# A fused transformer layer on eight cores: transfers emitted a few steps later, casts in halves, two buffers for the output projection

### Which function is being tuned?

```python
def swiglu(x, w_gate, w_up, w_down):
    return (jax.nn.silu(x @ w_gate) * (x @ w_up)) @ w_down

def causal_block_attention(q, k, v, scale, combine):
    ...
        s = jnp.where(causal, s, jnp.finfo(jnp.float32).min)
        p = jax.nn.softmax(s, axis=-1)
        w = combine(p).astype(v.dtype)
        outs.append(jnp.einsum('bhqk,bkhd->bqhd', w, vb))
    return jnp.concatenate(outs, axis=1)

def hybrid_mixer(...):
    proj = h @ w_in                                         # (B, S, 2208)
    dq, dk, dv, cq, ckv, kr = jnp.split(proj, IN_SPLITS, axis=-1)
    ...   # A: 4 heads of differential attention, RoPE on q and k
    od = causal_block_attention(dq, dk, dv, DIFF_HEAD_DIM ** -0.5,
                                lambda p: p[:, :, 0] - lam * p[:, :, 1])
    od = rmsnorm(od, diff_subln) * (1 - lam_init)
    ...   # B: 4 heads of latent attention, ranks 384 (q) and 256 (kv)
    om = causal_block_attention(qm, km, mv, MLA_QK_DIM ** -0.5, lambda p: p[:, :, 0])
    om = rmsnorm(om.reshape(B, S, MLA_WIDTH), mla_out_norm)
    return jnp.concatenate([od, om], axis=-1) @ w_out

def reference(x, c, positions, ...):
    c_act = jax.nn.silu(c)
    mod = (c_act @ w_ada[l] + b_ada[l]).reshape(B, N_MOD, D)[:, :, None, :]
    sh1, sc1, g1, sh2, sc2, g2, sh3, sc3, g3 = [mod[:, j] for j in range(N_MOD)]
    u = modulate(rmsnorm(h, ffn1_norm[l]), sh1, sc1)
    h = h + 0.5 * g1 * swiglu(u, ffn1_w_gate[l], ffn1_w_up[l], ffn1_w_down[l])
    u = modulate(rmsnorm(h, mix_norm[l]), sh2, sc2)
    h = h + g2 * hybrid_mixer(u, cos_d, sin_d, cos_r, sin_r, ...)
    u = modulate(rmsnorm(h, ffn2_norm[l]), sh3, sc3)
    h = h + 0.5 * g3 * swiglu(u, ffn2_w_gate[l], ffn2_w_up[l], ffn2_w_down[l])
    return rmsnorm(h, final_norm)
```

### What does the change do?

- The ring of mixer weights loads one unit in every fourth step of lane M, in place of all that fit at each release; a weight that is asked for before that is loaded at once.
- A transfer that waits for a result is put off by 1 to 4 steps of its lane (`later`, `run_posts`): stores and reloads of the residual tiles, the first loads of the mixer's norms, the tables, loads and stores of the output projection.
- The output projection works in two buffers: `QK` for even tiles, the first half of `VA` together with `TAB` for odd ones. GpSimd writes the ones back into `VA` afterwards.
- The casts of the second feed-forward's weights (DRAM to DRAM) go in 76 halves of 64 rows, one in every 5 steps of lane F, in place of 38 whole units, one in every 11.
- There are 4 residual tiles in place of 3, and 2 scratch tiles `ftM` in place of 3.
- The weight of an attention step in the first query chunk is 1.7 in place of 1.0 while an evacuation is under way; the lambdas are computed after the modulation units 8 to 11; lane M starts by lane F's clock.

```diff
@@ -194,24 +194,28 @@
...
         self.on = False
+        self.paced = False
 
...
 
-    def pump(self):
-        while self.on and self.pending and self.free:
+    def pump(self, n=99):
+        while self.on and self.pending and self.free and n > 0:
+            n -= 1
             key, load = self.pending.popleft()
...
     def get(self, key):
-        self.pump()
+        while key not in self.loaded:
+            self.pump(1)
         return self.loaded[key]
...
         self.free.append(self.loaded.pop(key))
-        self.pump()
+        if not self.paced:
+            self.pump()
 
...
@@ -281,8 +285,8 @@
...
         xtR = [Res(f"xt{k}") for k in range(NK)]
-        HST = [tile(f"hst{i}", [128, 512], F32) for i in range(3)]
-        ftM = Rot([tile(f"ftm{i}", [128, 512], F32) for i in range(3)])
+        HST = [tile(f"hst{i}", [128, 512], F32) for i in range(4)]
+        ftM = Rot([tile(f"ftm{i}", [128, 512], F32) for i in range(2)])
         ftF = Rot([tile(f"ftf{i}", [128, 512], F32) for i in range(2)])
...
@@ -326,6 +330,9 @@
...
         MIXP = fpieces(MIXB, mixR)
+        VAF, TABF = VA[:, 0:4096].bitcast(F32), TAB[:].bitcast(F32)
+        VTP = [(VAF[:, k * 512:(k + 1) * 512], vaR) for k in range(4)] + [(TABF[:, k * 512:(k + 1) * 512], tabR[2 * k:2 * k + 2]) for k in range(4)]
+        OUTP = [QKP, VTP]
         MUS = [(MU[:].bitcast(F32)[:, k * 1024 + 512:(k + 1) * 1024], muR[k * 4 + 2:k * 4 + 4]) for k in range(NK)]
...
@@ -402,7 +411,9 @@
...
                         assert res.w is not None
-                        S.dma("sp", r=[res], w=[WFR[b]], stream=f"wf{b}", out=WF[b][:, 0:n], in_=(sgu if kind == "gu" else sdn)[fi][j])
+                        o = S.dma("sp", r=[res], w=[WFR[b]], stream=f"wf{b}", out=WF[b][:, 0:n], in_=(sgu if kind == "gu" else sdn)[fi][j])
+                        if id(res) in first2:
+                            S._dep(o, first2[id(res)], "raw")
                     wf.plan((fi, ps, kind, j), load)
...
@@ -464,13 +475,16 @@
...
 
-            while not avail():
-                yield None
+            if not avail():
+                while not avail():
+                    yield None
+                for _ in range(3):
+                    yield 0
             for h in range(2):
...
             if ("pre", key, 0) in flags and ("pre", key, 1) in flags:
-                lag = min(lag, 4)
+                lag = min(lag, 6)
             for _ in range(lag + (6 if lag > 4 and dense[0] else 0)):
...
@@ -490,7 +504,7 @@
...
                 if nxt is not None and k % 4 == 3 and nxt[2]():
-                    load_half(pcs, nxt[0], nxt[1], tag, k // 4)
+                    later("m" if key[0] == "mu" else "f", 2, functools.partial(load_half, pcs, nxt[0], nxt[1], tag, k // 4))
                     flags.add(("pre", nxt[3], k // 4))
...
@@ -550,11 +567,21 @@
...
 
-        posts = []
-
-        def run_posts():
-            for _ in range(len(posts)):
-                posts.pop(0)()
+        posts = {"f": [], "m": []}
+        def later(lane, n, fn):
+            posts[lane].append([n, fn])
+        def run_posts(lane, everything=False):
+            due = []
+            for x in posts[lane]:
+                x[0] -= 1
+                if x[0] <= 0 or everything:
+                    due.append(x)
+            for x in due:
+                posts[lane].remove(x)
+                x[1]()
 
...
@@ -568,13 +595,13 @@
...
                     src, res = self.items[self.nl]
-                    i = (self.base + self.nl) % 3
+                    i = (self.base + self.nl) % 4
                     t, tR = HST[i]
...
             def slot(self, n):
-                i = (self.base + n) % 3
+                i = (self.base + n) % 4
                 return HST[i], i
...
@@ -696,7 +723,7 @@
...
                             flags.add(("h", di, s, tt))
-                    posts.append(post)
+                    later("f", 2, post)
                     ri += 1
...
@@ -861,7 +888,7 @@
...
                         extra.popleft()()
-                    yield W_ATT * (1.0 if r == 0 else 0.6)
+                    yield W_ATT * ((1.7 if nd else 1.0) if qc == 0 else 1.0 if r == 0 else 0.6)
             while extra:
...
@@ -972,11 +999,10 @@
...
                 mside.append(norm_gen(hD[0][s, tt], hR[0][s][tt], tag, pcs, psM, sqM, rsM.items[tt % 2], MUv[tt], 1, s,
-                                      functools.partial(there, tt), lambda: True, ("mu", s, tt), 14, nxt, True))
+                                      functools.partial(there, tt), lambda: True, ("mu", s, tt), 16, nxt, True))
             for tt, pcs, tag in ((0, MIXP, "MIX"), (1, MUS, "MUS")):
                 assert there(tt)
-                for h in range(2):
-                    load_half(pcs, hD[0][s, tt], hR[0][s][tt], tag, h)
+                later("m", 2, functools.partial(load_tile, pcs, hD[0][s, tt], hR[0][s][tt], tag))
             flags.add(("pre", ("mu", s, 1), 0))
...
@@ -991,7 +1017,7 @@
...
 
-            load_tab(s, True)
+            later("m", 3, functools.partial(load_tab, s, True))
             for a in range(2):
...
@@ -1139,16 +1165,32 @@
...
                 if s == 0 and a == 0:
-                    extra = [lambda: None] * 10 + [functools.partial(ada_unit, j, wm, WM, WMR) for j in range(32, 36)]
+                    extra = [lambda: None] * 22 + [functools.partial(ada_unit, j, wm, WM, WMR) for j in range(32, 36)]
                     extra += [lambda: derive(2, "sb"), lambda: derive(2, "g")]
...
 
-            def oload(tt):
-                load_tile(QKP, hD[0][s, tt], hR[0][s][tt], "QK")
-            oload(0)
+            def oflat(tt, h):
+                return QK[:].bitcast(F32)[:, h * 2048:(h + 1) * 2048] if tt % 2 == 0 else (TABF if h else VAF)
+            def oload(tt, h):
+                ks = range(4 * h, 4 * h + 4)
+                S.dma("sp", r=[hR[0][s][tt][k] for k in ks], w=[x for k in ks for x in OUTP[tt % 2][k][1]], stream=f"ol{tt % 2}{h}",
+                      out=oflat(tt, h), in_=hD[0][s, tt, :, 4 * h:4 * h + 4, :].rearrange("p k n -> p (k n)"))
+            def ostore(tt, h):
+                ks = range(4 * h, 4 * h + 4)
+                S.dma("sp", r=[x for k in ks for x in OUTP[tt % 2][k][1]], w=[hR[1][s][tt][k] for k in ks], stream=f"os{tt % 2}{h}",
+                      out=hD[1][s, tt, :, 4 * h:4 * h + 4, :].rearrange("p k n -> p (k n)"), in_=oflat(tt, h))
+                if h == 1:
+                    flags.add(("h", 1, s, tt))
+                if tt < 2:
+                    later("m", 4, functools.partial(oload, tt + 2, h))
+            for tt in range(2):
+                for h in range(2):
+                    later("m", 2, functools.partial(oload, tt, h))
             for w in range(4):
...
@@ -1188,27 +1230,19 @@
...
                           start=(j == 0), stop=(j == NK - 1))
-                    t, tR = QKP[m]
+                    t, tR = OUTP[tt % 2][m]
                     I("dve", "scalar_tensor_tensor", r=[PR[po], scR[1][1]] + tR, w=tR, out=t, in0=PS[po],
...
                     next(nxt, None)
-                    if m in (4, 7):
-                        if m == 7:
-                            yield W_OUT
-                        h = 0 if m == 4 else 1
-                        ks = range(4 * h, 4 * h + 4)
-                        flat = QK[:].bitcast(F32)
-                        S.dma("sp", r=[x for k in ks for x in QKP[k][1]], w=[hR[1][s][tt][k] for k in ks], stream=f"QKs{h}",
-                              out=hD[1][s, tt, :, 4 * h:4 * h + 4, :].rearrange("p k n -> p (k n)"), in_=flat[:, h * 2048:(h + 1) * 2048])
-                        if tt < 3:
-                            S.dma("sp", r=[hR[0][s][tt + 1][k] for k in ks], w=[x for k in ks for x in QKP[k][1]], stream=f"QK{h}",
-                                  out=flat[:, h * 2048:(h + 1) * 2048], in_=hD[0][s, tt + 1, :, 4 * h:4 * h + 4, :].rearrange("p k n -> p (k n)"))
-                    if m == 7:
-                        flags.add(("h", 1, s, tt))
+                    if m in (3, 7):
+                        later("m", 2, functools.partial(ostore, tt, m // 4))
                     yield W_OUT
...
                     yield 0.5
+            for _ in range(3):
+                yield W_OUT
+            I("pool", "memset", w=vaR, ap=vaug[:, :, :, 128:129], constant=1.0)
             for w in range(4):
...
@@ -1216,7 +1250,7 @@
...
             dma_group([accsbR], [], "c6", [(lam_sb[:, i, :], lamv[i:i + 1, :].broadcast_to([128, 64])) for i in range(4)])
-            yield 40.0
+            yield 16.0
             I("dve", "tensor_tensor", r=[accsbR], w=[accsbR], out=lam_sb[:, 0, :], in0=lam_sb[:, 0, :], in1=lam_sb[:, 1, :], op=ALU.mult)
...
@@ -1225,16 +1259,21 @@
...
 
+        def until(us):
+            while clock[0] < us:
+                yield None
         def lane_m():
-            yield 45.0
+            yield from until(40.0)
             wm.on = True
+            wm.paced = True
             wm.pump()
```

(35 more changed lines are left out.)

### What does the profiler show before the change?

How to read it: one execution, slowest core, us unless ns; L and a number is a source line. 1 busy time by engine, 2 the same in 40 slices (tenths; PEclk the granted TensorE clock), 3 DMA queues, 4 the chain that set the end, 5 groups by cost and what they waited for, 6 DMA issues and landing times.

```text
span 3064.6 us, 42690 instructions; the slowest of 8 cores (3034.3 to 3064.6 us)
## 1 busy us (share of the span) xinstructions
PE 2842.9 (93%) x16528; PEld 1356.0 (44%) x16528; DVE 1403.2 (46%) x2808; ACT 1254.9 (41%) x1750; POOL 75.0 (2%) x147
## 2 busy tenths in 40 slices
PE   3799998999899999999978999999999999999998
PEld 1344443444454444544434445444454444444443
DVE  3564215344455455244446545654535443532532
ACT  2421205345434456444245443555755524322311
POOL 1000000000000000000000000000000000000000
PEclk9899999999999999999989999999999999999999
DMA  9886685475914934553883333434345278336436
GB/s 193 170 160 154 168 218 158 134 206 129 219 62 115 201 99 105 119 153 112 247 265 117 96 110 113 140 100 131 86 137 162 99 251 262 138 106 203 165 119 224
DMA packets 144138, 470.76 MB, mean 154 GB/s; under 512 B 17376, under 2 KB 21216, under 8 KB 129760
## 3 DMA queue, kind: packets, MB, share of 16 engines
q1 hardware_dynamic: 127600, 399.80, 40.9%
q0 software_dynamic: 16336, 68.23, 14.2%
HBM read 452.83 MB, written 100.66 MB: 181 GB/s over the span
## 4 chain that ended last, share of the span: by engine, by line
PE 76%; DMA 11%; ACT 5%; DVE 5%; issue 1%; SPq 1%; POOL 0%; ACTq 0%; DVEq 0%; POOLq 0%
PE psall L127 76%; ACT pt L127 3%; DMA wf<-sdn 2%; DMA wm<-w_ada 1%; DMA h<-hst 1%; DMA h<-qk 1%; DMA wf<-w_ada 1%; DMA accsb<-pos 1%; DMA hst<-xL 1%; SPq L127 1%; ACT mu L127 1%; DVE mu L127 1%; DVE ftm L127 1%; DVE accsb L127 1%; ACT L127 1%
## 5 line engine op out<-in xcount | busy, mean ns | idle before, releaser
L127 PE MATMUL psall<-uf,wf 128*128 128x512 bf16 x4224 | 1037.1, 384 | 30.5 <-DVE hst L127 6.6
L127 ACT ACTIVATE pt<-psall 128x1024 bf16<-128x1024 f32 (+3 forms) x520 | 453.0, 872 | 457.3 <-PE psall L127 455.8
L127 PEld LDWEIGHTS psall<-uf,wf 128*128 128x128 bf16 x4224 | 400.2, 99 | 462.5 <-issue 28.7
L127 PE MATMUL psall<-actf,wf 128*128 128x512 bf16 x2112 | 516.3, 386 | 16.8 <-DMA wf<-sdn 16.8
L127 ACT ACTIVATE ftf<-psall 128x512 f32<-128x512 f32 x352 | 210.1, 597 | 660.0 <-PE psall L127 645.9
L127 DVE SCALAR_TENSOR_TENSOR ftf<-ftf,psall 128x512 f32<-128x512 f32 x352 | 241.1, 685 | 448.0 <-ACT ftf L127 416.8
L127 PE MATMUL psall<-mu,wm 128*128 128x512 bf16 (+2 forms) x1312 | 328.6, 381 | 12.5 <-ACT mu L127 8.2
L127 PE MATMUL psall<-mixb,wf 128*128 128x512 bf16 x1408 | 321.4, 383 | 8.6 <-ACT mixb L127 4.9
L127 PEld LDWEIGHTS psall<-actf,wf 128*128 128x128 bf16 x2112 | 200.7, 99 | 227.6 <-issue 20.2
L127 DVE SCALAR_TENSOR_TENSOR hst<-psall,SC,hst 128x512 f32<-128x512 f32 x120 | 90.0, 750 | 426.1 <-PE psall L127 315.3
L127 DVE TENSOR_TENSOR actf<-ftf,psall 128x512 bf16<-128x512 f32 x264 | 180.9, 685 | 195.2 <-PE psall L127 192.7
(11 more groups left out here) (113 smaller groups left out, 1991.5 us busy)
## 6 DMA issues: line engine op xcount, KB each, us to landing
wf<-sgu SPq DMA_DIRECT2D x242, 512.0 KB, 3.9
wf<-sdn SPq DMA_DIRECT2D x192, 352.0 KB, 4.1
h<-hst SPq DMA_DIRECT2D x120, 256.0 KB, 4.5
xt<-h SPq DMA_DIRECT2D x30, 1024.0 KB, 7.1
wm<-w_ada POOLq DMA_DIRECT2D x32, 512.0 KB, 12.1
hst<-xL SPq DMA_DIRECT2D x64, 256.0 KB, 6.4
qk<-h SPq DMA_DIRECT2D x16, 1024.0 KB, 6.5
h<-qk SPq DMA_DIRECT2D x16, 1024.0 KB, 9.7
```

What stands on the lines that cost most here:

```text
L127: ins = getattr(eng, o.fn[0])(**o.fn[1])
```

### How long did it take before?

| what | value |
| --- | --- |
| median time, 3 runs | 3062.91 us (3060.36 to 3077.14) |
| the profiled execution, its own time | 3066.18 us |
| its span on the slowest core (core 1) | 3064.6 us; the others 3034.3 to 3063.4 us |
| mean granted TensorE clock of core 1 | 0.980 |
| PE busy | 2842.9 us, 93% of the span |
| DVE, ACT busy | 1403.2 us (46%), 1254.9 us (41%) |
| DMA | mean 154 GB/s; queue of SyncE 40.9%, queue of GpSimd 14.2% of the 16 engines' span |
| PE busy from 0 to 90 us | 33.7 us |
| PE busy from 450 to 540 us (mixer s = 0 begins) | 73.4 us, granted clock 0.96 |
| PE busy from 1530 to 1620 us (mixer s = 1 begins) | 66.6 us, granted clock 0.87 |
| PE busy from 2610 to 2970 us, each 90 us | 90.0 us, granted clock 1.00 |

### Did it help?

New time over old: 1.0132, so slower.

The changed kernel took 3105.69 us (median of 4 runs, 3100.74 to 3107.49) against 3062.24 us for the kernel before; the ratio is 1.0132, 95% interval 1.0102 to 1.0163. The two medians differ by 43 us, and the ratio stands for 40 us. In many executions of the experiments the cores of one die ran at a lowered clock, so a *die value* is given as well: the slowest core of a die whose mean clock was above 0.974, as the median over such dies. It is 3099.1 us for the changed kernel (8 dies), and for the kernel before 3063.0 us (5 dies, the chip of the first three experiments) and 3065.5 us (13 dies, the chip of the last three). The kernel before thus differs by 2.5 us between these two chips; the changed kernel was measured with neither of these two sets, and a difference taken across sets carries about that much.

The account below looks back on a forecast made before the run. TensorE, busy 2842.9 of 3064.6 us, was taken to bound the kernel; gains of 37 us, less 3 us for casts and scratch tiles, gave 3029 us, 8 times in 10 between 2998 and 3062.

Parts of the forecast that it names:

- That TensorE bounds the kernel and only idle time and the clock can change: Whole kernel: TensorE busy 2842.9 of 3064.6 us, no matmul removed; only idle stretches and the lower clock can be won.
- What the sum was made of: Whole kernel: gains at both mixer starts, residual tiles, down weights, attention weights and modulation; 37 us, less 3 us.
- the priced terms: Whole kernel: gains of 14, 5, 9, 6 and 3 us, less 3 us for casts and scratch tiles.
- That putting the mixer's first loads and the tables off saves 14 of 25 us at the start of mixer s = 1: Start of mixer s = 1: waits of 7.4 and 9.5 us plus 8 us of clock; transfers put off win 14 us.
- 5 us from the wait for a weight at the start of mixer s = 0: Start of mixer s = 0: one 5.4 us wait for a down-projection weight, and its clock; 5 us won.
- The strongest way to end slower: Start of mixer s = 1: SyncE waits for last store, weights late; 25 us lost, 5 won, 3083 us; slower 0.1.
- Residual tiles, 9 us together with the other down weights: Waits for residual tiles, 11.1 us, and other waits for down weights, 7 us; 9 us of these won.
- 6 us from heavier weights in the first query chunks: First query chunks of attention: of 55.6 us waiting behind ACT's pt, heavier step weights may give 6 us.
- 3 us from a modulation unit: Modulation: a unit may give 3 us.
- the first 90 us unchanged: Start of the kernel: the first 90 us, with 33.7 us busy, stay as they are.
- 3 us for 76 casts and two scratch tiles: Feed-forward weight casts and scratch tiles: a cost of 3 us, taken off the 37 us of gains.

Follow-up runs that it names:

- the first three experiments: Changed kernel with output-projection buffers exchanged, 3103.9 us; with the norms' timing of the kernel before, 3061.9 us; with both edits, 3062.0 us (die values).
- the last three: Changed kernel with lag 4 alone, 3086.5 us; kernel before with lag 6 alone, 3085.9 us; changed kernel with other norm edits undone, 3084.9 us (die values).

### Why was the prediction wrong?

The forecast was 3029 us (2998 to 3062), faster. It came out at 3105.69 us against 3062.24 us, a ratio of 1.0132 (1.0102 to 1.0163).

**The main cause** is the timing of the norms. A norm is a generator that is advanced step by step beside the matmuls. The change makes a norm whose tile is already loaded wait 6 steps in place of 4 (its *lag*), other mixer norms 16 in place of 14, adds three steps after a tile that had to be waited for, and emits the next tile's load two steps later. With these edits alone taken back, everything else of the change kept, the slowest core of an undisturbed die took 3061.9 us; the changed kernel takes 3099.1 us by the same measure and the kernel before 3063.0 us. On one and the same chip, with the two buffers of the output projection exchanged in both, the kernel took 3103.9 us with the norm edits and 3062.0 us without. With the 6 put back to 4 alone it took 3086.5 us, with the other edits taken back alone 3084.9 us, and the kernel before with the 6 alone went from 3065.5 to 3085.9 us.

**The mechanism where it is seen best.** A mixer tile has six projections, and behind each the norm of the next tile is advanced by 4 steps, 24 in all. With a lag of 4 the norm needs 4 + 10 (squares and sums) + 1 + 8 (scaling and applying) = 23 yields and ends in the 24th step. With a lag of 6 two steps are left over, and they are emitted right ahead of the matmuls that read them. The timeline of PE shows it in the changed kernel: matmuls on `mu`, the norm's output, with 2.23, 0.67, 0.32, 0.32, 0.69 and 0.58 us of idle time, one behind another, each ended by ACT's mu. In the projections of mixer s = 1 on core 3 these waits were 4.3 us before, 10.3 us in the changed kernel, 2.2 us with the lag back at 4 and 7.1 us in the kernel before with a lag of 6. The lost time of that stretch (its length less the unbroken time of its matmuls) went from 18.6 to 35.6 us and, with the lag back, to 20.3 us. A part of it is the clock. On core 3 the granted clock of the stretch was 1.00 before, 0.95 in the changed kernel and 1.00 again with the lag back; in the changed kernel it is 0.52 and 0.53 for two pieces of 7 us that begin inside two such chains of waits, and 1.00 elsewhere in it, which costs about 7 of the 17 us. The levels in the traces of the kernel before and of the changed one are 0.5 and 1.0 of full speed and nothing between; the Trainium skill, "TensorE: Matmul & The Clock Gate", section "What's actually happening", has a table of two states, 1.2 and 2.4 GHz, and these two traces agree.

**How far the mechanism reaches.** The projections of both mixers account for 21 of the 40 us of lost time (17.0 and 4.0 us). The rest is spread over the start, the way between the mixers, the rest of mixer s = 1 and the tail. It went with the norm edits too, since the whole came back to 3061.9 us, but by what waits is not shown.

**Point by point.**

- *That TensorE bounds the kernel and only idle time and the clock can change.* Right: 16528 matmuls in both, busy 2842.9 and 2848.5 us, and the difference of 40 us in the spans is found in lost time.
- *What the sum was made of.* This step failed, twice over. The sum priced transfers, weights and attention steps, and put the norm edits at nothing without a reason, though they stand in the diff; the list of the change above leaves them out as well. They were worth 37 us. A step that a generator yields ahead of a norm is no idle time of an engine, but it moves the norm against a reader that comes at a fixed place. And the 34 us that the priced terms were to give did not come either: with the norm edits taken back, all of them together came to 1.1 us (3061.9 us against 3063.0 us).
- *That putting the mixer's first loads and the tables off saves 14 of 25 us at the start of mixer s = 1.* Wrong: the time lost between the mixers rose from 21.0 to 25.6 us, and the longest wait for a down-projection weight from 9.5 to 29.8 us on the slowest core. The forecast itself said that the issue time of the tables stays; it then let the six weight buffers cover part of it. The mixer's first loads and the tables held the queue of SyncE 21 us before (6.65 us for the loads, 14.46 us for the tables) and 28 us after, with the DMA engines at a share of 1.01. Even with the norms timed as before the lost time there was 23.5 us, so this part of the change gave nothing back in any run.
- *5 us from the wait for a weight at the start of mixer s = 0.* Wrong: that wait went from 5.4 to 6.7 us.
- *The strongest way to end slower: the tables wait for the last store of the output projection, and mixer weights loaded one at a time come late, at 3083 us.* The side was right, the mechanism wrong. With the two buffers exchanged, so that the last store leaves from another tile, the kernel took 3103.9 us; in the changed kernel the queue waits 0.5 us for such a store where the tables are loaded. In the changed kernel no wait of PE for a weight of the mixer's projections is among its waits, only those for modulation weights in the same ring.
- *Residual tiles, 9 us together with the other down weights.* Mis-sized: waits for residual tiles went from 11.1 to 14.7 us with a fourth tile and later posts, the waits for down weights other than the longest from 7.3 to 0.4 us, together 3.3 us less on the slowest cores. On each of the eight cores the waits for residual tiles rose, from 5.7 to 11.1 us before to 12.4 to 17.6 us after.
- *6 us from heavier weights in the first query chunks.* Not borne out, though the total seems to agree: the waits for ACT's pt fell from 55.6 to 48.2 us, but the 55.6 us contain the 7.44 us at the start of mixer s = 1 that the forecast had counted already, and without them the slowest cores of the two kernels have 48.2 us each.
- *3 us from a modulation unit, and the first 90 us unchanged.* Both undersized, and without effect on the whole: PE is busy 41.9 us there in place of 33.7 us, and its waits for modulation weights in the mixers' ring fell from 23.1 to 13.1 us. It was given back before the first mixer: the time lost up to there rose from 86.3 to 91.7 us.
- *3 us for 76 casts and two scratch tiles.* Not resolved: it is one of the terms that together came to 1.1 us.

More table loads of ScalarE are not the cause of the 37 us, though they grew from 92 to 105 (118.0 to 134.7 us busy): with the norms timed as before there were still 103, and the time was that of the kernel before. Where one falls between two applications of a norm it lengthens the wait: one stands ahead of the wait of 2.23 us above. One took 1283 ns here; the Trainium skill, "ScalarE: Activation LUTs", section "What ACT_TABLE_LOAD costs", gives the same figure, and the trace agrees.

Left open: how the part of the other norm edits (14 us when they alone are taken back) divides among the 16 steps, the three extra steps and the put-off load, and why the queue of SyncE stands 28 us in place of 21 us. Neither was tried.

### What carries over to other kernels?

Where generators are merged into one order at build time, count the steps between a producer and the place where its reader comes, before and after the change: two steps more in a chain that had one to spare cost 13 to 20 us of 3065 here, with no matmul and no byte added. Price every number in a diff that moves a producer, also where it looks like slack. Take a single long wait out of a total before the total is compared, when that wait is priced elsewhere. Emitting a transfer later did not help here, where the issue of the transfers themselves held the queue; look at the wait inside the window of the stall, since a wait of the same name 40 us earlier misled me here (14.5 us there, 0.5 us at the tables).

### What did the runs show of the hardware that was not expected?

Issuing 8 table loads of 128 KB held the queue of SyncE 14.46 us in the kernel before and 24.75 us in the changed one, though its own wait for the last store was 0.5 us, while the DMA engines' share was 0.99 to 1.01. In the run with the buffers exchanged the same hold fell on other transfers, 14.76 us on two mixer loads and 12.43 us on the tables, with the sum unchanged (28 us). The median issue of a table load is 0.6 us, so the same transfer can hold the queue for very different times. What decides it was not tried.

A few short waits of TensorE in a row went along with a fall of the granted clock that outlasted them. On core 3 of the changed kernel it was busy 4.79 of the 8 us from 1671 to 1679 us, at 1.00, and the next 7 us ran at 0.53; it was busy 5.76 of the 8 us from 1637 to 1645 us, at 1.00, and the next 7 us ran at 0.52.
